# Attention 1 with its units without bias first and its neighbourhood units behind them

## The diff under test

The eight units without bias come first in the list, the eight neighbourhood units behind them. The indices of biases are counted from the first neighbourhood unit. The loads of the last four biases are issued behind the last load of the projection's weights instead of behind its second. VectorE empties the modulation columns ahead of step 4 instead of step 3.

```diff
         att1 = []
+        for h in range(4):
+            for qb in range(2):
+                att1.append(dict(
+                    q=[QD[0:96, h, P * qb:P * qb + P]], k=[KD[0:96, h, :]],
+                    bias=None, turn=(TBANK[qb],), o=[slice(0, P)], dst=4 + h,
+                    v=[[VD[:, kt, P * h:P * h + P] for kt in range(4)]]))
         for t in range(4):
             for qb in range(2):
                 att1.append(dict(
...
-        for h in range(4):
-            for qb in range(2):
-                att1.append(dict(
...
         NB_ = len(att1) - 8
+        FIRST_NB = len(att1) - NB_
...
                     if u["bias"]:
-                        dve.wait_ge(S("bias_ready"), i + 1)
+                        n = i - FIRST_NB
+                        dve.wait_ge(S("bias_ready"), n + 1)
                         for m in range(2):
                             local = PS[2 * (i % 2) + m][:, CTX:]
-                            dve.tensor_tensor(local, local, BTS[i % NBT][:, m, :], ALU.add).then_inc(S("biased"), 1)
+                            dve.tensor_tensor(local, local, BTS[n % NBT][:, m, :], ALU.add).then_inc(S("biased"), 1)
                     for m in range(nm):
                         if u["bias"]:
-                            dve.wait_ge(S("biased"), 2 * i + m + 1)
+                            dve.wait_ge(S("biased"), 2 * n + m + 1)
...
-                    t, qb = att1[i]["bias"]
+                    t, qb = att1[FIRST_NB + i]["bias"]
...
-                if r == split_at[of["odo"][2]]:
+                if r == split_at[of["odo"][3]] + 1:
                     load_bias(NBT, NB_)
...
-                if i == 3:
+                if i == 4:
                     dve_mods(dve, 9, 10, 6)
```

More of the change, by code:

```diff
@@ L762, in trunk @@
                     v=[[VCT[:, kt, P * t + 64 * m:P * t + 64 * m + 64] for kt in range(4)] for m in range(2)]))
-        for h in range(4):
-            for qb in range(2):
-                att1.append(dict(
-                    q=[QD[0:96, h, P * qb:P * qb + P]], k=[KD[0:96, h, :]],
-                    bias=None, turn=(TBANK[qb],), o=[slice(0, P)], dst=4 + h,
-                    v=[[VD[:, kt, P * h:P * h + P] for kt in range(4)]]))
         NB_ = len(att1) - 8
+        FIRST_NB = len(att1) - NB_
         turns, turned_last = [0], {}
```

## The program it belongs to

```python
s_loc = einsum('brqhd,brkhd->bhrqk', qg, kg) * scale + bias      # neighbourhood, with mask
s_ctx = einsum('brqhd,bkhd->bhrqk', qg, k_ctx) * scale
p = softmax(concatenate([s_loc, s_ctx], -1))
o_c = einsum(p[..., :n_loc], vg) + einsum(p[..., n_loc:], v_ctx)
o_d = blocked_attention(q_d, k_d, v_d, one_map, scale_d)         # latent heads, no bias
y = concatenate([o_c, o_d], -1) @ w_out
...
x = x + g1 * rmsnorm(y, norm_g[l, 1])
x = x + g2 * rmsnorm(moe_swiglu(modulate(rmsnorm(x, ...), sh2, sc2)), norm_g[l, 3])
```

## Baseline

| | before |
|---|---|
| time, median of 3 runs | 1896.15 us (1895.96 to 1896.84) |
| the profiled execution: own time, span | 1897.83 us, 1895.9 us |
| granted TensorE clock, mean over the span | 0.982 |
| busy: PE, DVE, ACT, POOL | 1827.2, 1260.8, 1074.7, 26.0 us |
| first scores of attention 1 | 795.87 us |

### Profiler output for the unedited kernel

One profiled execution on the slowest core, in us unless ns is written; L12 is line 12 of the kernel. 1 busy time (PEld: TensorE's weight loads), 2 busy tenths in 40 slices (PEclk: granted clock), 3 DMA queues, 4 the chain that ended last, 5 costly groups with the idle time before them and its releaser, 6 DMA issues.

```text
span 1895.9 us, 23206 instructions
## 1 busy us (share of the span) xinstructions
PE 1827.2 (96%) x9612; PEld 1483.7 (78%) x9612; DVE 1260.8 (66%) x1189; ACT 1074.7 (57%) x1098; POOL 26.0 (1%) x27
## 2 busy tenths in 40 slices
PE   6998898999999989989999999999999999999998
PEld 4876576888888868658888888888888888888886
DVE  4343726222233363273888889889898898988987
ACT  5332635222232254364777777777777777777775
POOL 0000000000000001120000000000000000000000
PEclk9998998999999989999899999999999999999999
DMA  9653225533232262444999999999999999999994
GB/s 336 189 179 111 65 92 163 170 102 98 89 110 91 89 217 78 113 127 146 328 369 371 367 377 333 368 380 364 366 339 371 375 360 378 330 379 366 361 373 177
DMA packets 263216, 473.89 MB, mean 250 GB/s; under 512 B 16120, under 2 KB 115376, under 8 KB 263104
## 3 DMA queue, kind: packets, MB, share of 16 engines
q1 hardware_dynamic: 262720, 471.38, 70.6%
q0 software_dynamic: 384, 0.95, 0.2%
HBM read 471.25 MB, written 1.05 MB: 249 GB/s over the span
## 4 chain that ended last, share of the span: by engine, by line
PE 91%; DVE 4%; ACT 2%; issue 1%; SPq 1%; DMA 1%; ACTq 0%; DVEq 0%
PE bank L543 27%; PE bank L545 27%; PE bank L544 27%; PE bank L610 2%; PE bank L2195 1%; PE bank L2158 1%; PE bank L400 1%; PE bank L618 1%; DMA raw_weights<-in_ev_w_in 1%; ACT split_high L522 1%; SPq L1088 1%; PE bank L816 0%; PE bank L924 0%; PE bank L898 0%; DVE small L966 0%
## 5 line engine op out<-in xcount | busy, mean ns | idle before, releaser
L1686 DVE TENSOR_TENSOR split_low<-raw_weights,split_high 128x2048 fp32r<-128x2048 f32 x224 | 513.0, 2290 | 42.6 <-ACT split_high L1431 41.7
L1431 ACT ACTIVATE split_high<-raw_weights 128x2048 fp32r<-128x2048 f32 x222 | 426.1, 1920 | 139.6 <-PE bank L545 139.6
L527 DVE TENSOR_TENSOR split_low<-raw_weights,split_high 128x1024 fp32r<-128x1024 f32 x118 | 144.1, 1226 | 293.6 <-ACT split_high L522 293.6
L543 PE MATMUL bank<-h_high,split_high 128*128 128x512 f32 (+1 forms) x832 | 318.0, 382 | 8.0 <-DVE h_low L457 4.2
L544 PE MATMUL bank<-h_low,split_high 128*128 128x512 f32 (+1 forms) x832 | 315.1, 379 | 0.0
L545 PE MATMUL bank<-h_high,split_low 128*128 128x512 f32 (+1 forms) x832 | 314.6, 378 | 0.0
L1686 DVE TENSOR_TENSOR h_low<-raw_weights,h_high 128x2048 fp32r<-128x2048 f32 x112 | 256.8, 2293 | 54.3 <-ACT h_high L1431 53.3
L543 PE MATMUL bank<-split_high,xe_high 128*128 128x512 f32 x672 | 266.4, 396 | 0.0
L545 PE MATMUL bank<-split_high,xe_low 128*128 128x512 f32 x672 | 262.3, 390 | 0.0
L544 PE MATMUL bank<-split_low,xe_high 128*128 128x512 f32 x672 | 262.0, 390 | 0.0
L1431 ACT ACTIVATE h_high<-raw_weights 128x2048 fp32r<-128x2048 f32 x112 | 214.9, 1919 | 50.2 <-PE bank L545 50.2
(11 more groups left out here) (281 smaller groups left out, 2437.6 us busy)
## 6 DMA issues: line engine op xcount, KB each, us to landing
raw_weights<-in_moe_w SPq DMA_DIRECT2D x336, 1024.0 KB, 7.2
raw_weights<-in_w_mod SPq DMA_DIRECT2D x48, 1024.0 KB, 6.2
raw_weights<-in_ffn_w SPq DMA_DIRECT2D x33, 1024.0 KB, 5.3
raw_weights<-in_ev_w_in SPq DMA_DIRECT2D x10, 1024.0 KB, 10.3
raw_weights<-in_od_w_in SPq DMA_DIRECT2D x8, 1024.0 KB, 8.8
raw_weights<-in_ev_w_out SPq DMA_DIRECT2D x4, 1024.0 KB, 6.6
raw_weights<-in_od_w_out SPq DMA_DIRECT2D x4, 1024.0 KB, 8.2
overlay<-in_rpb SPq DMA_DIRECT2D x32, 64.0 KB, 3.0
```

What stands on the lines that cost most here:

```text
L527: dve.tensor_tensor(half_of(s, j, SPL[:, s % NSPLIT, :]), half_of(s, j, raw_of(split_at[s])), half_of(s, j, SPH[:, s % NSPLIT, :]).bitcast ...
L543: pe.matmul(ps, wh, xh, start=first, stop=False)
L1431: act.activation(esplit(u)[0], RAW[:, u % NRAW, :], ACT.Copy).then_inc(S("e_high"), 1)
L1686: dve.tensor_tensor(lo, RAW[:, u % NRAW, :], hi.bitcast(F32), ALU.subtract).then_inc(S("e_low"), 1)
```

## Measured

The edit hardly moved the run time (+0.29%).

| | before | after |
|---|---|---|
| time, median of 10 runs | 1896.45 us (1894.95 to 1897.53) | 1903.06 us (1898.64 to 1905.25) |
| ratio after / before | | 1.0029, 95% interval 1.0021 to 1.0037 |
| profiled execution: own time, span | 1897.83, 1895.9 us | 1904.16, 1902.4 us |
| first scores of attention 1 | 795.87 us | 795.80 us |
| first matmul of the projection | 853.90 us | 858.71 us |

The kernel is slower by 0.29%, about 5.5 us (4.0 to 7.0); the two medians lie 6.6 us apart. In the profiled pair 4.9 of 6.5 us arise inside attention 1.

A forecast was written before the change was run, and what follows sets the result against it. Attention 1 was taken as paced by a loop from VectorE to TensorE and back, no engine full, its end moving the kernel's one for one. Terms: -3.3 + 0 + 2.2 + 0.5 = -0.6 us, 1895.5 us; range 1892 to 1899.

The forecast's parts named there:

- the term for collisions: Attention 1, neighbourhood units: one or two scalings colliding with GpSimd's bias masking where there was one, 0.5 us more on average.
- a way to the slower side: Attention 1: three scalings collide with GpSimd, splits fully exposed in VectorE's loop; some 5 us more, 1901 us.
- The wait of 3.57 us for the modulation columns: Attention 1, VectorE before the modulation columns leave their bank: wait should vanish, modulation matmuls stay; 3.3 us credited.
- The splits themselves: Projection weights' splits, now among two-map units: cost about 0.3 us each, 0.4 us each comes back; over three they cancel.
- The dearer end of the stage: End of attention 1, draining through a two-map unit: more bias, maximum, exponentials, scalings and transposes; 2.2 us dearer.

## Afterwards

### Why the prediction was wrong

The prediction said 1895.5 us, 1892 to 1899, and no change; the kernel takes 1903.06 us, slower by 0.29% (0.21 to 0.37%). The main cause is that VectorE's scalings and splits collide with GpSimd's masking of the last four biases. The new order puts these masks into the phase where VectorE has both to do and never waits. With the masks of the last four biases cut to 8 of 512 columns, and nothing else altered, the changed kernel took 1896.31 us, 0.9998 of the kernel before (0.9989 to 1.0007), and attention 1 shrank from 62.91 to 57.59 us. Executions at one mean granted clock show the same size: at 0.983 the changed kernel took 1900.76 us (median of 3 runs), with small masks 1895.53 us (3 runs), 5.2 us less; the kernel before took 1897.51 us (11 runs).

The step that failed is the term for collisions. The prediction expected one or two colliding scalings where there was one, 0.5 us more on average. By its own row, 3.00 us for a scaling that takes 0.88 us undisturbed, half a collision more is 1.06 us, so the term was too small even for what it counted. Measured were five instructions, three scalings and two splits, 5.3 us too long in sum against 2.1 us before. Two things were missed:

- That splits collide too. The prediction let each last as long as an undisturbed one, 1.23 us, of which 0.3 us would be paid; two lasted 2.29 us beside a mask. The Trainium skill says it (SBUF — State Buffer, "Who interferes with whom"): a VectorE instruction with two inputs in SBUF contends with a GpSimd instruction that reads SBUF, and so does `tensor_scalar` in a two-port mode. This trace agrees: splits took 2.29 for 1.22 us and scalings up to 2.74 for 0.88 us, while bias additions with one operand in a bank (0.75 us) and maxima (1.27 us) kept their length beside the same masks. Whether the scalings ran in such a mode, no trace here shows.
- That the splits use up the slack which hid part of a collision. Among neighbourhood units VectorE used to idle 0.95 us in every second step. With a split there it runs without a gap, 7.17 us for two units when no mask disturbs it, and 5.3 us of excess cost 5.32 us. With the splits moved to the units without bias, 3.9 us of excess cost only 2.6 us (attention 1 took 59.75 us with whole and 57.16 us with small masks), and the kernel with whole masks took 1899.91 us.

The prediction had named a way to the slower side that comes near this: three scalings collide instead of one and the splits are fully exposed, some 5 us more, 1901 us, with a chance of 0.10 for more than 0.2% slower. The three scalings came, though one of them only 0.29 us too long; in place of exposed splits came the collisions of the splits, 2.14 us.

Why the masks lie there: a bias buffer comes free when its unit has used it, so SyncE can only load the last four biases once the first neighbourhood unit has run. In the kernel after it stood 16.7 us behind the first bias addition before it could issue them, so their later place among the loads did not delay them. When these units went behind, these masks went with them, from 805.87 to 819.47 us before to 824.90 to 840.44 us after, to the very steps with the splits.

The other terms held roughly, without the masks:

- The wait of 3.57 us for the modulation columns, credited with 3.3 us, did vanish. VectorE then waited for scores behind the same modulation matmuls among the units without bias (1.50, 2.86 and 0.85 us). These eight units take 19.5 us from their first maximum to the next phase, 20.5 us before, but three splits left them too. So this 1 us does not measure the wait alone.
- The splits themselves are cheaper than said where no mask disturbs them: 7.17 us for two neighbourhood units with a split, 7.09 us without one before, 0.1 us in place of 0.3 us. Moved back among the units without bias, three of them lengthened that phase from 19.5 to 20.7 us, 0.4 us each, as forecast. So this term is a gain of about 1 us and not 0.
- The dearer end of the stage, which now drains through a unit of two maps, was put at 2.2 us, though its parts as written (0.76 and 0.60 us, and as much again) add up to 2.7 us. Behind the last reciprocal, shown here before and after, it grew from 5.94 to 8.85 us, of which 1.63 us are the lower clock; it took 7.21 us in two profiles in which the clock did not fall. With the bias addition and second maximum ahead of it (0.75 and 0.6 us) that makes about 2.6 us.

```profile
847.96 0.16 DVE L875 RECIPROCAL small<-small 128x1 f32<-128x1 f32 x1 [0.24 <-ACT y L830]
```

```profile
849.86 0.17 DVE L877 RECIPROCAL small<-small 128x2 f32<-128x2 f32 x1 [0.19 <-ACT y L831]
```

Together these three were forecast as 1.1 us of gain. With the masks of the last four biases cut to 8 columns in both orders, and the excess of the lower clock taken off, attention 1 takes 55.96 us in the new order and about 56.6 us in the old: 0.7 us, too little for the times to show. By what is left of this, an estimate, the vanished wait brought about 2.3 us.

What stays open is the clock. Of the 6.5 us between the two profiled executions, 1.6 us come from the lower granted clock at the end of the attention and 1.7 us from behind it; no run lays either to the change. The clock fell inside the stage in three of the six profiles (of the two kernels and four variants of them), with either order, and the stretch from the projection to the end lies between 1042.0 and 1043.7 us in all six. Over whole executions the mean granted clock was 0.9816 in ten runs of the kernel after and 0.9834 in 33 of the kernel before. At equal clock, 0.983, the medians lie 3.2 us apart and not 6.6 us; by these few runs, an estimate, about half of the measured loss goes with a lower clock. But with small masks the mean was 0.9824 in the new order and 0.9825 in the old, so the order by itself does not explain it. At 0.983 the new order with small masks is 2.0 us below the kernel before: about the 1.4 us that the one collision there is estimated to cost, and the 0.7 us of the order. Whether the longer idle times of TensorE make the drop more frequent was not tried. The later emptying of the modulation columns and the later loads were not run alone.

### What to carry to other kernels

When a phase is moved, look at what the other engines do beside it afterwards: here the same instructions in another order put GpSimd's masks under VectorE's SBUF work, and nothing in the dependencies shows that. Count as exposed to such masks the kinds of VectorE instruction that grew long here: the subtractions of two SBUF tiles as well as the scalings from SBUF to SBUF. And an idle gap in a loop is not free room for new work if it has been hiding something: with the splits in the gap of 0.95 us, 5.3 us of collisions cost 5.32 us.

### What the hardware showed that was not expected

Collisions go both ways. Beside a split, masks of 128x512 took 2.24 and 2.12 instead of 1.3 us; with masks of only 8 columns GpSimd's timeline shows one of them last 1.06 us in place of 0.20 us while a split of 1.22 us ran from 824.02 us:

```profile
823.91 0.26 POOL L1181 TENSOR_TENSOR overlay<-overlay,constants 128x8 f32<-128x8 f32 x1 [31.15 <-DMA overlay<-in_rpb]
824.25 1.06 POOL L1183 TENSOR_TENSOR overlay<-overlay,constants 128x8 f32<-128x8 f32 x1
825.27 0.20 POOL L1181 TENSOR_TENSOR overlay<-overlay,constants 128x8 f32<-128x8 f32 x1
```

A collision with two masks back to back costs a pair of scalings about 2 us (2.74 to 3.00 for 0.88 us): each scaling of the pair is held by one mask. In the kernel after the two took 1.33 and 1.49 us in place of 0.48 us, and the gap of under 0.1 us between the masks did not let both through.
